# Placing 48 modulation rows within the branch merges of an output tile

## What was changed

The rows are handed out by another rule. Before, merge number i (0 to 31) is followed by rows 48 * i // 29 up to 48 * (i + 1) // 29: one or two rows behind each merge up to number 28, none behind the last three. After, in each tile 2 rows stand behind the merge of branch 0, 3 behind that of branch 1, 1 behind that of branch 2, and none behind that of branch 3.

```diff
+        def rows_before(i):
+
+            return 6 * (i // 4) + (0, 2, 5, 6)[i % 4]
+
...
-                    for t in range(min(48, 48 * i // 29), min(48, 48 * (i + 1) // 29)):
+                    for t in range(rows_before(i), rows_before(i + 1)):
                         dve.wait_ge(S(f"rows{t % 4}"), 16 * (t // 4 + 1))
                         for c in range(2):
```

## The computation

```python
# first block, end of each layer
proj = jnp.einsum('bsnc,ncd->bsnd', branches, w_o_branch[l])
gates = jax.nn.sigmoid(merge.reshape(B, S, N_BRANCH, D) + b_gate[l])
merged = jnp.sum(gates * proj, axis=2)
out = merged @ w_out[l]
x = _layer_norm(DEEPNORM_ALPHA * x + out, ln_g[l], ln_b[l])
...
# second block, start of each layer
sc, scc = jax.nn.silu(c), jax.nn.silu(c_ctx)
mod_x = (sc @ w_ada[i] + b_ada[i])[:, None, :]
mod_c = scc @ w_ada[i] + b_ada[i]
```

## Baseline

| what | value |
|---|---|
| median of 3 runs | 3286.87 us (3282.99 to 3288.82) |
| profiled execution, its own time | 3291.4 us |
| its span | 3289.6 us |
| PE busy | 3130.7 us (95%) |
| DVE busy | 1504.0 us (46%) |
| ACT busy | 1168.3 us (36%) |
| POOL busy | 1476.5 us (45%) |
| modulation sweeps (L1802) | 144 of mean 2.055 us from loads into BR, and 48 from the merging buffer |
| the merge stage of the first layer, about | 575 to 842 us |

### Its profile

One profiled execution on the slowest core, in us unless ns is written; L12 is line 12 of the kernel. 1 busy time (PEld: TensorE's weight loads), 2 busy tenths in 40 slices (PEclk: granted clock), 3 DMA queues, 4 the chain that ended last, 5 costly groups with the idle time before them and its releaser, 6 DMA issues. The chain is left out here.

```text
span 3289.6 us, 51571 instructions
## 1 busy us (share of the span) xinstructions
PE 3130.7 (95%) x21064; PEld 2497.8 (76%) x21064; DVE 1504.0 (46%) x2357; ACT 1168.3 (36%) x1916; POOL 1476.5 (45%) x791
## 2 busy tenths in 40 slices
PE   8899999999898999999998989999999998999999
PEld 6785686887678756868786756888888875678887
DVE  7642284999666322949996355300100023520000
ACT  6325333422262344253224445322122234532221
POOL 4433553454444235535452266444334434745454
PEclk9999999999999999999999999999999999999999
DMA  4012132655220121325552200111121111022332
GB/s 134 9 32 68 52 108 72 211 199 192 88 65 3 41 71 51 110 92 199 206 176 97 82 14 27 52 65 65 58 71 59 64 64 37 21 84 96 96 96 96
DMA packets 76843, 281.28 MB, mean 86 GB/s; under 512 B 8640, under 2 KB 8640, under 8 KB 76096
## 3 DMA queue, kind: packets, MB, share of 16 engines
q1 hardware_dynamic: 76608, 277.98, 25.5%
HBM read 275.85 MB, written 2.10 MB: 84 GB/s over the span
## 5 line engine op out<-in xcount | busy, mean ns | idle before, releaser
L131 POOL TENSOR_TENSOR lows<-ring,highs 128x1024 fp32r<-128x1024 f32 x374 | 943.5, 2524 | 1487.9 <-ACT highs L123 1454.3
L155 PE MATMUL ps<-x_high,highs 128*128 128x512 f32 x2064 | 821.7, 398 | 41.9 <-ACT highs L123 23.9
L158 PE MATMUL ps<-x_low,highs 128*128 128x512 f32 x2064 | 807.6, 391 | 0.0
L123 ACT ACTIVATE highs<-ring 128x1024 fp32r<-128x1024 f32 x374 | 394.9, 1056 | 699.0 <-PE ps L155 344.9
L155 PEld LDWEIGHTS ps<-x_high,highs 128*128 128x128 f32 x2064 | 389.4, 189 | 146.9 <-issue 52.2
L158 PEld LDWEIGHTS ps<-x_low,highs 128*128 128x128 f32 x2064 | 389.7, 189 | 81.2 <-issue 3.6
L1802 DVE CUSTOM_DVE_ANT_0 BR<-BR 128x1024 f32<-128x1024 f32 x144 | 295.9, 2055 | 6.8
L2854 DVE TENSOR_TENSOR hidden_scratch<-ps,hidden_scratch 128x512 f32<-128x512 f32 x44 | 30.4, 692 | 545.3 <-PE ps L2152 536.9
L736 PE MATMUL ps<-x_high,lows 128*128 128x512 f32 x1024 | 252.9, 389 | 0.0
L736 PEld LDWEIGHTS ps<-x_high,lows 128*128 128x128 f32 x1024 | 192.2, 188 | 39.9
L2728 DVE SCALAR_TENSOR_TENSOR BR<-ps,mod,BR 128x512 f32<-128x512 f32 x72 | 47.4, 662 | 360.7 <-PE ps L167 360.7
(11 more groups left out here) (451 smaller groups left out, 5418.7 us busy)
## 6 DMA issues: line engine op xcount, KB each, us to landing
ring<-in_w SPq DMA_DIRECT2D x408, 512.0 KB, 3.5
BR<-in_ada SPq DMA_DIRECT2D x72, 512.0 KB, 3.6
merging<-in_ada SPq DMA_DIRECT2D x24, 512.0 KB, 3.6
X<-in_xT SPq DMA_DIRECT2D x4, 512.0 KB, 6.7
X<-in_memT SPq DMA_DIRECT2D x2, 1024.0 KB, 5.8
BR<-in_cond SPq DMA_DIRECT2D x4, 512.0 KB, 4.7
out<-BR SPq DMA_DIRECT2D x8, 256.0 KB, 4.3
cst<-in_cst SPq DMA_DIRECT2D x1, 1408.0 KB, 6.5
```

What stands on the lines that cost most here:

```text
L123: nc.scalar.activation(self.high(n), self.chunk(n), ACT.Copy).then_inc(self.hi_made, 1)
L131: nc.gpsimd.tensor_tensor(self.low(n), self.chunk(n), self.high(n).bitcast(F32), ALU.subtract).then_inc(self.lo_made, 1)
L155: mm = nc.tensor.matmul(ps, high, xhigh, start=start, stop=False)
L158: nc.tensor.matmul(ps, high, xlow, start=False, stop=False)
```

## A guess before measuring

DVE and PE were taken to run neck and neck in the merge stage. Order +2.5 us and last tile +10 us make +12.5 a layer, +25 for two layers; predicted 3311 us, range 3298 to 3320.

## Measured

Slower: a run takes 0.77% more time than it did.

| | kernel before | kernel after |
|---|---|---|
| median of 6 runs | 3288.80 us (3282.99 to 3293.10) | 3315.13 us (3312.84 to 3316.90) |
| ratio to the kernel before | | 1.0077, 95% interval 1.0066 to 1.0089 |
| profiled execution, its own time | 3291.4 us | 3316.9 us |
| its span | 3289.6 us | 3315.1 us |

The account below looks back on a forecast made before the run.

Parts of the forecast that it names:

- DVE and PE neck and neck, and no work added: Merge stage: an output tile costs PE 32.6 us and DVE about 31 us; the change adds and removes no work.
- Six rows a tile give back the 6.6 us a layer of PE stalls that a lagging DVE caused: Inside the merge stage: at six rows a tile DVE keeps up, which can give back PE's four waits, 6.6 us.
- A late merge in the first tile costs PE some 7 us in the second: First tile: all six rows ahead of its last merge make it about 8 us later; PE waits some 7 us.
- Later tiles lose 0 to 1 us each: Tiles after the first: rows ahead of each last merge cost PE waits of 0 to 1 us.
- The six rows of the last tile put the last merge 10 us further behind PE: Last tile: six rows, not two, add 16.5 us of DVE work, started about 6.5 us less late: +10 us.
- The rival, that DVE stays saturated and the stage ends with the sum of its work: Merge stage: DVE stays saturated, stalls are merely moved, time 3286 us; the chance given for a time within 0.2% was 0.07.

Follow-up runs that it names:

- the copy one gate later: The changed kernel with ACT's high copy of a merged tile behind the next tile's second gate and the weight copies that follow it: 3322.52 us, ratio 1.0101.

## Looking back

### Why the time came out so

The main cause is the order of the rows within a tile. All six modulation rows of a tile, swept by DVE, now stand ahead of the merge of its last branch, where before one or two stood behind it. With the same six rows a tile and only that order put back in the first seven tiles (1, 2, 1, 2 rows behind the four branches), the kernel took 3297.5 us, 9.3 above the kernel before instead of 26.3: the order costs 17 us. Made alone, on the old counts of rows per tile, it cost 19.8 us (3308.0 against 3288.2). The other part, six rows in each tile and so six in the last, costs the rest: 9.3 us alone, 6.5 beside the new order.

**Forecast of the whole: 3311 us, 3298 to 3320.** Measured 3315.1, +26.3 us where +25 was summed. The direction and the late merge in the first tile were foreseen; that the sum came so near is in part luck, as two of its terms were 6 to 7 us off in opposite directions and the slow clock below stood in none.

**DVE and PE neck and neck, and no work added.** Held. DVE is busy 1504.3 us after and 1504.0 before.

**Six rows a tile give back the 6.6 us a layer of PE stalls that a lagging DVE caused.** The four old stalls of the first layer are gone, but new ones of 10.7 us stand in their place. With six rows a tile and the old order in the first seven tiles they were 2.6 us.

**A late merge in the first tile costs PE some 7 us in the second.** Shown, a little smaller. The merge ended 28.5 us after the stage's start against 22.5 before, 6 us later and not 8, and PE stalled 5.4 us. The link is ACT's copy of the merged tile, which in program order stands ahead of the next weight chunk: moved behind that chunk, the stall went, and the kernel took 3307.3 us, 15.4 above the kernel before measured beside it, instead of 26.3.

**Later tiles lose 0 to 1 us each.** This step missed in size and in cause. The second, third and fourth of the new waits (1.4, 1.6 and 2.3 us, in the sixth to eighth tiles) come from weight chunks that queue behind row loads on the one sending engine, and row loads go at DVE's pace. The prediction did not look at that queue. These waits cost little: with the weight chunks sent up to three rows earlier they vanished, but the time fell by only some 4 us of 26.3, within the intervals, and PE's wait at the end grew from 5.5 to 9.7 us.

**The six rows of the last tile put the last merge 10 us further behind PE.** This term was mis-sized as a place in the timeline: from the last product to the end of the last merge it was 4.1 us before and 7.4 after, +3.3. The last tile's products themselves came late, by the 2.3 us wait and a slow clock behind it, and its twelve sweeps took 1.85 us each, not 2.06. PE's arrival at the output projection moved by 8.2 us, where 2.5 was said (9 us of new waits in place of 6.6). The two misses, +5.7 and -6.7 us, cancel in the time of the last merge, which came 11.5 us later. Grouped afterwards by cause and not by place, the terms stand closer: order +9 a layer, 18 in all (measured 17.0 and 19.8), and six rows a tile +3.4 a layer, 7 in all (measured 9.3 and 6.5).

**Not foreseen: the clock.** In the first layer's stage 27 matmuls after PE's waits of 5.4, 2.3 and 5.5 us started every 0.43 us and not every 0.23, about 5.4 us more on PE, where the kernel before had none. With the waits (16.2 us against 8.8) that is 12.8 of the 13.7 us by which this layer grew.

**The rival, that DVE stays saturated and the stage ends with the sum of its work.** It fell for the change: DVE idled 16.5 us of the stage, against 2.9. But a form of it took back most of what the fullest repair gave. With the copy moved and the chunks sent ahead, PE had no stall over 0.8 us, and the kernel still took 3315.9 us, because the 96 sweeps took 205.3 us in the first layer, against 197.3 in the changed kernel and 189.4 with the rows spread. The forecast took each sweep at 2.06 us, but a sweep is not a fixed cost: see below. So the order acts in two ways, through the merge that comes late and through when sweeps and casts meet. With the rows spread, DVE's part of the first layer's stage was 7.9 us shorter than after the change, and its sweeps were 7.9 us shorter too, with about the same idle time. With the new order on the old counts that part was 7.5 us longer than before the change, with 11.3 us more idle time and 1.8 us less of sweeps. How the 17 us divide between the two ways was not separated; no run had a sweep that is free of the casts.

### What to carry to other kernels

When filler work is woven into a pipeline, what counts is which work stands ahead of the step that others wait for. Put filler behind a tile's last result, not before it, even if the engine then seems to end the tile late; and let it run out before the last tile. A wait that an in-order engine has ahead of unrelated work (here ACT's copy ahead of the next weights) carries one engine's delay to all. Removing waits one by one can give back less than they add up to: here, between two engines that were both busy for over 90% of the stage, 6.0 us of stalls taken from PE in the first layer shortened DVE's part of its stage by 1.8.

### What the runs showed of the hardware

A modulation sweep (two inputs in SBUF) takes 1.22 us, unless a cast of POOL is under way when it starts: then it ends 1.08 us after the cast's end and takes up to 3.4 us. In the first layer after the change all 42 sweeps that started during a cast took 2.08 to 3.41 us, and the other 54 took 1.22. In the timeline of the kernel after, the cast from 836.25 ends at 838.64 and the sweep from 836.55 at 839.72; the cast from 838.81 ends at 841.97 and the sweep from 839.76 at 843.05. That second cast took 3.16 us, not 2.39, as it had begun during the sweep before. So the later of the two waits for the other to finish. The Trainium skill, "SBUF — State Buffer", section "Who interferes with whom", calls the port pair that VectorE and GpSimd share an exclusive lock, and has a VectorE instruction with two SBUF inputs contend with a GpSimd one that reads SBUF. By that rule, the trace agrees. Sweeps that met a running cast in this way were 42 of 96 after the change, 38 with the rows spread, 43 with both repairs and 30 with the copy one gate later, and the sum of the 96 was 197.3, 189.4, 205.3 and 174.2 us, with no change of work. The smallest sum belongs to the slowest kernel, in which DVE lost 29.1 us in waits for the copy.

PE's granted clock fell after some short waits. Two stretches of the kernel after:

```profile
835.00:840.00 5.00, 3.78 (x10) 2.96 (x11) 4.79 (x7) 2.69 (x3) 3.58 (x2) 0.66 0.66 270
850.00:855.00 5.00, 2.77 (x7) 2.22 (x8) 1.44 (x3) 1.57 (x2) 0.00 (x0) 0.50 0.00 0
```

One of the kernel before:

```profile
842.00:847.00 5.00, 4.18 (x18) 3.30 (x18) 0.69 (x1) 0.99 (x2) 0.00 (x0) 1.00 0.00 0
```

The columns are the stretch, its length, busy time of PE, PEld, DVE, ACT and POOL, then the clock, the DMA share and GB/s. The clock was 0.66 in the stretch with a 2.25 us wait and 0.50 in the one with a wait of 5.5 us: matmuls started every 0.43 us, the 1.2 GHz level, for 3.5 and some 4.4 us. In the kernel before, a wait of 2.17 us for the last merged tile, which ended at 842.82, left it at 1.00, and so that wait and the one of 2.25 us, of nearly equal length, had different prices. The Trainium skill, "TensorE: Matmul & The Clock Gate", section "What's actually happening", describes the throttled state as the default that activity releases, between 1.2 and 2.4 GHz. By that rule, the trace agrees, in the levels and in that the fall came after PE had waited.
